# One-hots of a mixture-of-experts gate: three DVE instructions per 8 tokens become four per token

## The edit

The buffer `here2` and its compare go, as does the wait between it and the multiply. For each of the 8 tokens there is now one compare of `iota16` with a per-partition scalar into `hot1`, and three instructions (one for each bf16 part) that compare the quarter's 32 columns of `iota16` with a scalar and multiply by another, into `hot2`. Values, types and buffers of `hot1` and `hot2` stay as they were, and so does the signal to TensorE, which the last of the 32 instructions gives.

```diff
-        here2 = hots[:, 2688:2816].bitcast(BF16).rearrange("p (t e) -> p t e", t=GT)
...
-                    step(dve.tensor_tensor(here2, iota16[:, q * EQ:(q + 1) * EQ].unsqueeze(1).broadcast_to((P, GT, EQ)),
-                                           halves[:, 1, bass.ds(tok, GT)].unsqueeze(2).broadcast_to((P, GT, EQ)),
-                                           ALU.is_equal))
-                    dve.tensor_tensor(hot1[:, s], iota16[:].unsqueeze(1).broadcast_to((P, GT, NK)),
-                                      halves[:, 0, bass.ds(tok, GT)].unsqueeze(2).broadcast_to((P, GT, NK)),
-                                      ALU.is_equal)
-                    last_step()
-                    dve.tensor_tensor(hot2[:, s], here2.unsqueeze(1).broadcast_to((P, 3, GT, EQ)),
-                                      parts[:, :, bass.ds(tok, GT)].unsqueeze(3).broadcast_to((P, 3, GT, EQ)),
-                                      ALU.mult).then_inc(hot_ready, 1)
+                    for t in range(GT):
+                        step_hot = dve.tensor_scalar(hot1[:, s, t, :], iota16[:], halves[:, 0, bass.ds(tok + t, 1)], None,
+                                                     ALU.is_equal)
+                        for c in range(3):
+                            step_hot = dve.tensor_scalar(hot2[:, s, c, t, :], iota16[:, q * EQ:(q + 1) * EQ],
+                                                         halves[:, 1, bass.ds(tok + t, 1)], parts[:, c, bass.ds(tok + t, 1)],
+                                                         ALU.is_equal, ALU.mult)
+                    step_hot.then_inc(hot_ready, 1)
...
-                    loop(2, GR if gates is not None else 0, body)
+                    loop(2, 0, body)
```

## What the kernel has to compute

```python
def peer_block(h, w_q, sub_keys, u_tab, v_tab):
    T = h.shape[0]
    q = (h @ w_q).reshape(T, PEER_HEADS, 2, D_HALF)
    s = jnp.einsum('thpe,pke->thpk', q, sub_keys).astype(jnp.float32)
    ...
    expert = e1 * N_KEYS + e2
    g = jax.nn.softmax(top_s, axis=-1)
    a = jnp.einsum('td,thkd->thk', h, u_tab[expert]).astype(jnp.float32)
    coef = (g * jax.nn.gelu(a)).astype(h.dtype)
    return jnp.einsum('thk,thkd->td', coef, v_tab[expert])
```

## Where the time went without the edit

| | |
|---|---|
| time, median of 3 runs | 2984.54 us |
| the profiled execution, span from first to last instruction | 2986.6 us |
| PE busy (matmul) | 2622.3 us, 88% |
| DVE busy | 1962.9 us, 66% |
| GpSimd (POOL) busy | 1369.3 us, 46% |
| ScalarE (ACT) busy | 810.3 us, 27% |
| chain that ended last, by engine | PE 58%, DVE 22%, issue 16%, POOL 3% |
| chain that ended last, DVE's largest line | L1301, 14% |

### Its profile

How to read it: one execution, slowest core, us unless ns; L and a number is a source line. 1 busy time by engine, 2 the same in 40 slices (tenths; PEclk the granted TensorE clock), 3 DMA queues, 4 the chain that set the end, 5 groups by cost and what they waited for, 6 DMA issues and landing times.

```text
span 2986.6 us, 55057 instructions
## 1 busy us (share of the span) xinstructions
PE 2622.3 (88%) x21835; PEld 2379.8 (80%) x21835; DVE 1962.9 (66%) x2664; ACT 810.3 (27%) x1066; POOL 1369.3 (46%) x572
## 2 busy tenths in 40 slices
PE   8898997878799889888999989978788998898887
PEld 3687877778798789878877878778677997898787
DVE  1122599997946991994154125999989458929941
ACT  1303213231252144113201132122312531342132
POOL 0413204554476567556521032045544764675565
PEclk9999998998999999999996589989989998999999
DMA  4333332222243334323653033323222432343332
GB/s 165 124 120 113 127 133 107 100 99 86 100 155 127 100 125 159 109 98 127 193 174 97 3 110 127 130 98 110 92 92 100 154 129 100 113 162 107 107 120 84
DMA packets 51284, 349.51 MB, mean 117 GB/s; under 512 B 6112, under 2 KB 6128, under 8 KB 11408
## 3 DMA queue, kind: packets, MB, share of 16 engines
q1 hardware_dynamic: 44928, 324.16, 31.7%
q0 software_dynamic: 6192, 22.95, 2.7%
HBM read 342.83 MB, written 4.26 MB: 116 GB/s over the span
## 4 chain that ended last, share of the span: by engine, by line
PE 58%; DVE 22%; issue 16%; POOL 3%; DVEq 1%; ACT 1%; DMA 0%; POOLq 0%; ACTq 0%
DVE hots L1301 14%; PE ps L611 9%; PE ps L601 8%; PE ps L612 8%; PE ps L617 8%; PE ps L585 4%; PE ps L511 3%; POOL w_lo L372 2%; PE ps L534 2%; DVE hots L1294 2%; PE ps L789 2%; PE ps L466 2%; DVE C_lo L1343 2%; PE ps L467 2%; PE ps L468 2%
## 5 line engine op out<-in xcount | busy, mean ns | idle before, releaser
L372 POOL TENSOR_TENSOR w_lo<-ring,w_hi 128x1024 fp32r<-128x1024 f32 x448 | 1196.2, 2670 | 1063.3 <-PE ps L612 821.5
L947 ACT ACTIVATE w_hi<-ring 128x1024 fp32r<-128x1024 f32 x448 | 473.1, 1057 | 960.7 <-PE ps L612 928.8
L611 PE MATMUL ps<-C_hi,w_hi 128*128 128x288 f32 x2048 | 655.7, 320 | 43.7 <-DVE C_lo L1343 29.9
L617 PE MATMUL ps<-C_hi,w_lo 128*128 128x288 f32 x2048 | 629.2, 307 | 0.0
L612 PE MATMUL ps<-C_lo,w_hi 128*128 128x288 f32 x2048 | 624.7, 305 | 0.0
L1301 DVE TENSOR_TENSOR hots<-hots,parts 128x768 bf16<-128x768 bf16 x304 | 569.2, 1873 | 0.0
L611 PE MATMUL ps<-h_hi,w_hi 128*128 128x288 f32 x1536 | 472.3, 307 | 11.6 <-POOL w_lo L372 8.0
L612 PE MATMUL ps<-h_lo,w_hi 128*128 128x288 f32 x1536 | 460.2, 300 | 0.0
L617 PE MATMUL ps<-h_hi,w_lo 128*128 128x288 f32 x1536 | 459.5, 299 | 0.0
L611 PEld LDWEIGHTS ps<-C_hi,w_hi 128*128 128x128 f32 x2048 | 409.4, 200 | 50.5 <-issue 28.5
L1297 DVE TENSOR_TENSOR hots<-iota,halves 128x1024 bf16<-128x1024 bf16 x304 | 421.0, 1385 | 0.0
(11 more groups left out here) (211 smaller groups left out, 2688.1 us busy)
## 6 DMA issues: line engine op xcount, KB each, us to landing
ring<-in_U SPq DMA_DIRECT2D x128, 1024.0 KB, 4.8
ring<-in_V SPq DMA_DIRECT2D x128, 1024.0 KB, 4.8
ring<-in_peer_q SPq DMA_DIRECT2D x16, 1024.0 KB, 4.7
ring<-in_w_in_v SPq DMA_DIRECT2D x8, 1024.0 KB, 6.7
ring<-in_w_in_u SPq DMA_DIRECT2D x8, 1024.0 KB, 4.7
ring<-in_w_out SPq DMA_DIRECT2D x8, 1024.0 KB, 4.7
work<-in_cache POOLq DMA_DIRECT2D x8, 512.0 KB, 5.4
big<-in_cache POOLq DMA_DIRECT2D x8, 512.0 KB, 7.1
```

The lines of the kernel that those rows point to most:

```text
L372: pool.tensor_tensor(w_lo[:, k % LO_SLOTS, :], ring[:, k // 2, (k % 2) * HBLK:(k % 2 + 1) * HBLK], w_hi[:, k % HI_SLOTS, :], ALU.subtract) ...
L611: one = pe.matmul(out, w_hi[:, h % HI_SLOTS, at], hi, start=start, stop=False)
L617: return pe.matmul(out, w_lo[:, h % LO_SLOTS, at], hi, start=False, stop=stop)
L947: act.activation(w_hi[:, k % HI_SLOTS, :], ring[:, bl % R, (k % 2) * HBLK:(k % 2 + 1) * HBLK], ACT.Copy).then_inc(hi_made, 1)
```

## Forecast, written ahead of the run

The prediction took DVE's one-hots, for which TensorE waits, to set the pace where the change acts: 1.1 us more for each of 304 groups, 335 us, added to 2985 gives about 3320 us, range 3060 to 3650.

## Measured

The kernel now needs 37.5% more time.

The kernel takes 4103.25 us, the median of 4 runs (4098.94 to 4110.89), against 2984.79 us of the kernel before in the same comparison: a ratio of 1.3747, with an interval of [1.3727, 1.3766]. It is 1118 us slower.

The account below looks back on a forecast made before the run.

Parts of the forecast that it names:

- The direction: Whole kernel: predicted slower, with a chance of 0.83 for slower by over 0.2%.
- What set the pace: Ahead of the gate matmuls: TensorE stands idle 213 us, nearly all of it waiting for DVE's one-hots, which set the pace.
- The fixed cost of 32 small instructions: DVE's one-hots, per group: 32 added instructions at 74 ns need 2.4 us before streaming, eating up the 2.4 us saved.
- The 110 ns for each instruction: DVE's new one-hot instructions: 110 ns each with streaming, scalars and addresses, 3.5 us per group, 1.1 us more than before.
- GpSimd keeps DVE out: One-hot stretches: GpSimd's subtractions and DVE's one-hots exclude each other, and still keep the new instructions out.
- the strongest rival: DVE's one-hots: reading one tensor, they no longer wait for GpSimd; kernel near 2880 us; faster by over 0.2% had 0.14.
- input and output in the same memory: DVE's new instructions: the reason given why GpSimd's work still keeps them out while it runs; no size of its own.

## Review

### Why the prediction was wrong

The direction was right and the size was not: 3320 us was forecast, with 3650 at most, and it took 4103.

**The cause.** The slowdown comes from the per-partition scalars (one bf16 value for each of the 128 partitions) that DVE's new instructions read. Each costs about 60 ns of DVE's time. A group of 8 tokens has 8 compares with one scalar (on 128 columns, called wide) and 24 compare-and-multiplies with two (on 32 columns, called narrow), 56 scalars, or 3.4 us per group and about 1030 us over 304 groups. With constants in place of the scalars the kernel took 3116 us; with scalars read from fixed addresses, the same number of instructions on the same columns, it took 4105 us: 988 us lie in the scalars alone, of a loss of 1118 us. With the 24 narrow instructions put back to the one compare and one multiply of before, and the 8 wide compares kept, the kernel took 3031 us, 41 us over the kernel before.

**What set the pace: right.** The prediction said that TensorE already waits for the one-hots that DVE builds, so that whatever DVE loses there, the kernel loses. TensorE's wait ahead of the gate matmuls went from 213 to 897 us. Its clock fell with it. In the kernel after, TensorE waited 1.07 us for one-hots and then multiplied without a pause from 560.4 to 565.0 us. In the part from 561.0 to 563.4 us, the view of stretches shows the granted clock at 0.50, the lower level of 1.2 GHz, and from 563.8 to 565.0 us at 1.00, the level of 2.4 GHz (columns: stretch, its length, busy us of PE, PEld, DVE, ACT and POOL, clock, DMA share, GB/s):

```profile
561.00:563.40 2.40, 2.40 (x18) 2.40 (x15) 2.40 (x7) 1.06 (x1) 1.38 (x1) 0.50 0.01 3
563.80:565.00 1.20, 1.20 (x11) 1.19 (x9) 1.20 (x5) 0.00 (x0) 0.60 (x1) 1.00 0.00 0
```

The mean clock fell from 0.935 to 0.811, and matmuls took longer (2622 us busy before, 3007 us after), but DVE was the later one all the same. With the scalars gone and the 32 instructions kept, the mean is back at 0.911: most of the fall goes with the scalars and the waiting. What the low clock adds to the time by itself was not measured; the sum below comes out without a term for it.

**The fixed cost of 32 small instructions: right in size, by luck.** The prediction took 74 ns for each, the duration of an instruction on 8 elements. What counts is the spacing, the distance from one start to the next: without scalars it is 77 ns for the instruction on 32 columns, whose own duration is 158 ns. A duration was read where a spacing was needed, and the two happened to be near each other.

**The 110 ns for each instruction: this term was mis-sized.** On top of the 74 ns the prediction allowed 36 ns for streaming, one or two scalars and the address together. On average an instruction took 189 ns (0.757 us for the four of a token). Streaming costs little: 96 more columns take 25 ns (102 less 77). Addresses cost nothing: with fixed ones the kernel took 4105 us. The scalars cost 61 ns on the wide and 121 ns on the narrow instructions. So a group took 6.06 us and not 3.5. Against 2.34 us before, from start to start, the extra per group was 3.72 us and not 1.1; 304 times 3.72 is 1131 us.

**GpSimd keeps DVE out: right, and it kept the strongest rival from coming true.** The rival was that an instruction with one tensor to read no longer waits for GpSimd. It does: a compare of 0.24 us took 2.43 us while a subtraction ran. In the trace of the kernel after, 317 of the one-hot instructions took over 50 ns longer than the median of their kind, wide or narrow, and every one of them overlapped a subtraction. By mean less median duration, the waits were about 534 us before (0.93, 0.17 and 0.66 us for the three instructions of a group) and about 680 us after (some 65 ns for each narrow instruction and 85 ns for each wide one). The Trainium skill, in "SBUF — State Buffer", section "Who interferes with whom", says that a `tensor_scalar` can enter a mode in which it uses two ports, and that it and a GpSimd instruction then exclude each other for a whole instruction. The trace agrees with the 2.43 us. The reason that the prediction gives, input and output in the same memory, was not tested by a run.

**The sum.** 1131 us more for the one-hots, about 150 us more of waiting for GpSimd, and 158 us less that DVE itself sat idle for the gate matmuls' result (292.9 to 134.7 us ahead of its multiplication into `C`) make about 1120 us; 1118 were measured. The prediction had neither of the last two terms; that they nearly cancel is luck.

### What to carry to other kernels

In these runs an instruction that reads a value per partition paid about 60 ns for each such value, on rows of 32 as of 128 columns. On 32 columns two of them cost 121 ns beside 77 ns for all the rest; on 128 columns one cost 61 ns beside 102. Two on 128 columns, other types and other widths were not measured. Before a broadcast operand over many short rows is replaced by one instruction per row, count the scalars (here 56 per group at 60 ns) and the instructions without them (here 77 to 102 ns each), and compare the sum with the long instructions that they replace (here 6.06 us against 2.34). For the price of a short instruction, read the distance between starts, in an instruction with the same operands. The duration of another short instruction leaves out what the operands cost.

### What the runs showed of the hardware that was not expected

- A bf16 scalar per partition costs 60 to 61 ns of an instruction's time, the second as much as the first. The spacing is 77, 138 and 198 ns on 32 columns with none, one and two, and 102 and 163 ns on 128 columns with none and one. A second operation, the multiply, adds nothing.
- 32 register operations per group on DVE for addresses formed from the loop counter, 9216 in all, did not change the time: without them the kernel took 4104.67 us, with them 4103.25 us.
- 96 more bf16 columns cost 25 ns, 3.8 columns per ns, with no scalar (102 less 77) and with one (163 less 138). The Trainium skill, in "VectorE: DVE Perf Modes", section "Mode 4×_2P — both tricks at once", has four elements per cycle for a `tensor_scalar` on bf16 columns. At the 0.96 GHz of that page's section "Specifications", 96 columns would take 25 ns, an estimate from that page, and the runs agree.
